# Down weights of the experts issued from GpSimd's queue instead of SyncE's

### Which function is being tuned?

```python
def expert_choice_moe(h, w_router, w_gate, w_up, w_down):
    B, L, D = h.shape                                   # 1, 512, 1024
    cap = EC_CAPACITY * L // N_EXPERTS                  # 64
    aff = jax.nn.softmax(h.astype(F32) @ w_router.astype(F32), axis=-1)
    gate, idx = lax.top_k(aff.transpose(0, 2, 1), cap)
    xs = jax.vmap(lambda hb, ib: hb[ib])(h, idx)
    a = jnp.einsum('becd,edf->becf', xs, w_gate)        # w_gate 16 x 1024 x 2048
    b = jnp.einsum('becd,edf->becf', xs, w_up)
    y = jnp.einsum('becf,efd->becd', jax.nn.silu(a) * b, w_down)
    y = y * gate.astype(y.dtype)[..., None]
    return jax.vmap(lambda yb, ib: jnp.zeros((L, D), yb.dtype).at[ib.reshape(-1)].add(
        yb.reshape(-1, D)))(y, idx)
```

### What was edited?

SyncE's list keeps the gate and up transfers. GpSimd issues the down transfers: the first two behind the same semaphore as before, and the others behind `y_part`, after the weighing of the choice of that expert.

```diff
             def expert_chunk(e, c):
                 s = 3 * (c % 2)
                 sp.dma_start(mslot[s], g_v[e, c]).then_inc(S(f"ew_in{s}"), 16)
                 sp.dma_start(mslot[s + 1], u_v[e, c]).then_inc(S(f"ew_in{s + 1}"), 16)
 
-            def expert_down(e, c):
-                s = 3 * (c % 2) + 2
-                sp.dma_start(mslot[s], d_v[e, c]).then_inc(S(f"ew_in{s}"), 16)
-
             sp.wait_ge(S("out1_filled"), 8)
             for c in range(2):
                 expert_chunk(0, c)
-                expert_down(0, c)
-
-            def refill(e, steps):
-
-                for kind, c in steps:
-                    if kind == "u":
-                        sp.wait_ge(S("ab_filled"), e * NFC + (c + 1))
-                        expert_chunk(e + (c + 2) // NFC, (c + 2) % NFC)
-                    else:
-                        sp.wait_ge(S("y_part"), e * NFC + (c + 1))
-                        expert_down(e + (c + 2) // NFC, (c + 2) % NFC)
+
+            def refill(e, chunks):
+
+                for c in chunks:
+                    sp.wait_ge(S("ab_filled"), e * NFC + (c + 1))
+                    expert_chunk(e + (c + 2) // NFC, (c + 2) % NFC)
 
             with sp.Fori(0, NE - 1) as e:
-                refill(e, (("u", 0), ("u", 1), ("d", 0), ("u", 2), ("d", 1), ("u", 3), ("d", 2), ("d", 3)))
-            refill(NE - 1, (("u", 0), ("u", 1), ("d", 0), ("d", 1)))
+                refill(e, range(NFC))
+            refill(NE - 1, range(2))
...
             pool.dma_start(iota, A["iota"].partition_broadcast(P)).then_inc(S("wr_in"), 16)
+            pool.wait_ge(S("out1_filled"), 8)
+            for c in range(2):
+                pool.dma_start(mslot[3 * c + 2], A["w_down"][0, c]).then_inc(S(f"ew_in{3 * c + 2}"), 16)
             pool.wait_ge(S("h2_made"), NT)
...
+            def expert_down(e, c):
+                s = 3 * (c % 2) + 2
+                pool.dma_start(mslot[s], A["w_down"][e, c]).then_inc(S(f"ew_in{s}"), 16)
+
+            def refill_down(e, chunks):
+
+                for c in chunks:
+                    pool.wait_ge(S("y_part"), e * NFC + (c + 1))
+                    expert_down(e + (c + 2) // NFC, (c + 2) % NFC)
+
             weigh_choice(0)
             pool.wait_ge(S("onehot_made"), 2 * NT)
-            with pool.Fori(1, NE) as e:
+            refill_down(0, range(NFC))
+            with pool.Fori(1, NE - 1) as e:
                 pool.wait_ge(S("gt_filled"), e)
                 weigh_choice(e)
+                refill_down(e, range(NFC))
+            pool.wait_ge(S("gt_filled"), NE - 1)
+            weigh_choice(NE - 1)
+            refill_down(NE - 1, range(2))
             second_pool(pool)
```

More of the change, by code:

```diff
@@ L1356, in _ @@
                 chunk(c)
-            g_v, u_v, d_v = A["w_gate"], A["w_up"], A["w_down"]
+            g_v, u_v = A["w_gate"], A["w_up"]
             def expert_chunk(e, c):
```

### Where does the old version spend its time?

The page is one execution under the profiler, slowest core; times in us unless marked ns, Lnnn a source line. Parts: engine busy times, 40 slices in busy tenths (PEclk is TensorE's granted clock), DMA queues, the critical chain, the costliest instruction groups (busy, mean ns, idle before and its releaser), DMA issues.

```text
span 2441.7 us, 27224 instructions
## 1 busy us (share of the span) xinstructions
PE 2291.5 (94%) x11570; PEld 1395.7 (57%) x11570; DVE 601.6 (25%) x924; ACT 466.4 (19%) x735; POOL 123.3 (5%) x141
## 2 busy tenths in 40 slices
PE   6999696999999999999999798999999989999997
PEld 2444545555555555555555444566554458887866
DVE  3203414011111111111111336411342142224212
ACT  1212410111111111111110314132230032223121
POOL 3420000000000000000000000121000000000000
PEclk9999896999999999999999899999999989999999
DMA  8212014999999999999998211000112112123220
GB/s 182 104 37 105 2 63 198 428 427 429 429 428 429 428 429 429 428 428 429 428 429 356 91 69 52 35 35 35 52 52 84 54 69 96 76 103 121 104 86 35
DMA packets 46617, 506.18 MB, mean 207 GB/s; under 512 B 6608, under 2 KB 6736, under 8 KB 11360
## 3 DMA queue, kind: packets, MB, share of 16 engines
q1 hardware_dynamic: 43984, 498.23, 50.0%
q0 software_dynamic: 2576, 7.14, 1.3%
HBM read 502.43 MB, written 2.10 MB: 207 GB/s over the span
## 4 chain that ended last, share of the span: by engine, by line
PE 82%; DMA 10%; DVE 4%; ACT 2%; issue 1%; POOL 0%; SPq 0%; DVEq 0%; ACTq 0%
PE bank L1726 15%; DMA arena<-in_w_down_dram 9%; PE bank L1747 8%; PE bank L1713 5%; PE bank L1521 5%; PE bank L593 5%; PE bank L475 3%; PE bank L723 3%; PE bank L724 3%; PE bank L725 3%; PE bank L500 3%; PE bank L775 2%; PE bank L1667 2%; PE bank L707 2%; PE bank L694 2%; PE bank L748 2%
## 5 line engine op out<-in xcount | busy, mean ns | idle before, releaser
L1726 PE MATMUL bank<-arena 128*64 128x256 f32 x4096 | 454.2, 381 | 0.7 <-issue 0.7
L1726 PEld LDWEIGHTS bank<-arena 128*64 128x64 f32 x4096 | 292.7, 137 | 165.5 <-issue 25.5
L1747 PE MATMUL bank<-arena 128*64 128x512 f32 x1024 | 233.7, 598 | 8.0 <-DMA arena<-in_w_down_dram 7.3
L2024 DVE TENSOR_TENSOR arena<-arena,bank 128x256 f32<-128x256 f32 x64 | 26.9, 421 | 503.6 <-ACT arena L2171 503.6
L1747 PEld LDWEIGHTS bank<-arena 128*64 128x64 f32 x1024 | 71.4, 138 | 136.8 <-issue 123.0
L723 PE MATMUL bank<-input_rounded,weight_rest 128*128 128x512 f32 x352 | 140.8, 400 | 4.9 <-DVE weight_rest L1024 4.9
L724 PE MATMUL bank<-input_rest,weight_rounded 128*128 128x512 f32 x352 | 140.8, 400 | 0.0
L725 PE MATMUL bank<-input_rounded,weight_rounded 128*128 128x512 f32 x352 | 138.6, 394 | 0.0
L1704 PE MATMUL bank<-arena 128*128 (+1 forms) x1024 | 122.7, 283 | 1.3 <-issue 1.3
L1704 PEld LDWEIGHTS bank<-arena 128*128 128x128 f32 x1024 | 122.1, 201 | 1.4 <-issue 1.4
L1713 PE MATMUL bank<-arena 128*128 128x512 f32 x256 | 121.3, 606 | 0.8 <-issue 0.8
(11 more groups left out here) (392 smaller groups left out, 2579.6 us busy)
## 6 DMA issues: line engine op xcount, KB each, us to landing
arena<-in_w_gate_dram SPq DMA_DIRECT2D x64, 2048.0 KB, 14.4
arena<-in_w_up_dram SPq DMA_DIRECT2D x64, 2048.0 KB, 18.9
arena<-in_w_down_dram SPq DMA_DIRECT2D x64, 2048.0 KB, 18.9
arena<-in_wpack_dram SPq DMA_DIRECT2D x83, 1024.0 KB, 4.9
arena<-in_xT_dram SPq DMA_DIRECT2D x2, 1024.0 KB, 9.8
arena<-in_x_dram SPq DMA_DIRECT2D x1, 2048.0 KB, 9.0
out_dram<-arena SPq DMA_DIRECT2D x4, 512.0 KB, 2.7
arena<-in_rpbw_dram POOLq DMA_DIRECT2D x16, 96.0 KB, 24.6
```

The source lines that it names most:

```text
L1726: last = mm(ab[64 * half:64 * half + 64, 256 * which:256 * which + 256], xsT[:, k, :], w[:, k, 256 * half:256 * half + 256], start=k == 0, ...
L1747: last = mm(bank[4 + n][64 * half:64 * half + 64, :], hidT[c % 2][:, P * t + 64 * half:P * t + 64 * half + 64], w[:, 2 * half + t, 512 * n ...
```

### How long did it take before?

| | before |
|---|---|
| median of 3 runs | 2443.93 us (2442.13 to 2444.78) |
| profiled execution, its own time | 2443.5 us |
| its span in the trace | 2441.7 us |
| granted TensorE clock, mean | 0.969 of full speed |
| TensorE busy (PE) | 2291.5 us, 94% |
| GpSimd busy (POOL) | 123.3 us, 5% |
| queue of SyncE (q1, hardware_dynamic) | 43,984 packets, 498.23 MB |
| queue of GpSimd (q0, software_dynamic) | 2,576 packets, 7.14 MB |
| first to last issue of a down weight | 356.6 to 1324.6 us |

### What was predicted before the run?

The prediction took the full DMA engines (428 GB/s, 58.8 us of transfers per expert) to set the expert stage's period, with TensorE nearly full too. It summed 2443.9 + 5.5 us of stall to about 2449.5 us, between 2438 and 2468.

### Did it help?

Run time stayed within half a per cent, up by 0.5%.

| | before | after |
|---|---|---|
| median of 13 runs each | 2443.23 us (2439.42 to 2444.78) | 2454.9 us (2446.26 to 2462.97) |
| ratio | | 1.005, 95% interval 1.0037 to 1.0063 |
| profiled execution, its own time | 2443.5 us | 2459.01 us |
| its span | 2441.7 us | 2457.3 us |
| expert stage, first gate matmul to the end of the last `down` | 930.33 us | 945.66 us |

The kernel became 11.7 us slower, and its times lie further apart. In the profiled pair all of the difference lies in the expert stage: 15.33 us there, against 15.5 us between the two executions' own times. The first block is the stage's row of the view by stretch before; the second has the stage's row after and two shorter stretches within it. The columns are those of the earlier trace rows.

What follows compares the result with a forecast made beforehand.

Steps and rivals of the forecast that it cites:

- SyncE's list runs in the order in which TensorE gives its slots back, so a second queue frees no transfer that was held up: Expert stage: no gate or up transfer stands behind a down wait that could be passed; that part of the change removes nothing.
- The two queues share the engines evenly: Expert stage, shown by no row: a down lands earlier, gate and up weights in flight later by up to 4.9 us.
- An up chunk lacks the room, and TensorE stalls once for about 5.5 us: The up chunk issued at 1009.43 lacks room for all the delay; TensorE stalls a little over one transfer, about 5.5 us.
- The stall is paid about once, since the engines never run dry: TensorE's later releases restore the room, so about 5.5 us is paid about once, not in each of 16 experts.
- The 7.3 us that TensorE waited for downs are not won back, since no bytes go away: Expert stage: the 7.3 us of waits for down weights do not come back, as the bytes moved stay the same.
- GpSimd has room for the issuing: Expert stage: GpSimd's own work is 1.2 us per expert, leaving room to issue the down transfers.
- The one term of the sum: TensorE's stall for up weights in the expert stage, about 5.5 us, added to 2443.9 us.
- the stall that returns: A way to much slower: TensorE's stall comes back with every expert; no chance of its own given.
- GpSimd's transfers did not move less efficiently: A way to much slower: GpSimd's transfers move less efficiently; no size or chance of its own given.
- two queues did not feed the engines more tightly: Strongest opposite way: tighter feeding, 58.3 us per expert, ending near 2437 us; faster by over 0.2% had 0.14.

### Why was the prediction right, and where its size was off?

The main cause: from a queue of its own a down overtakes gate and up weights that were issued before it and are needed sooner. The DMA engines were already full (428 GB/s at a busy share of 1.01), so what one transfer gains another loses. In the traced execution TensorE waited for up weights 14 times, 17.5 us in all, where before it had waited 12 times for down weights, 7.3 us. Three runs show that the order is the cause, and neither GpSimd nor a second queue as such:

- With the downs issued from ScalarE instead of GpSimd the kernel took 2456.27 us, 1.0058 of the kernel before (interval 1.0039 to 1.0077), as slow as the change (2454.9 us, 1.005).
- With all weights issued from GpSimd in one queue in the old order it took 2445.06 us, 1.0008 of the kernel before (0.9998 to 1.0017).
- With the downs still on GpSimd's queue, but an expert's first down held until the second gate chunk of that expert had landed, and in the first and the last expert the third down held behind the fourth gate chunk, it took 2445.16 us, 1.0005 of before (0.9995 to 1.0015), so the second queue as such cost no more than about 0.15%. Its traced stage was 933.88 us, against 945.66 us with the change and 930.33 us before. The other downs still overtook (downs landed in 14.0 us by median, with the change in 14.1 us): overtaking cost time only where the weights that were passed had none to spare.

The steps of the prediction, one by one:

- *SyncE's list runs in the order in which TensorE gives its slots back, so a second queue frees no transfer that was held up:* right. Before, TensorE never waited for gate or up weights, so there was nothing to win by issuing them past a down.
- *The two queues share the engines evenly:* supposed, and nearly so. With both queues at work they had 51.7% and 48.5% of the engines, together 427 GB/s. The Trainium skill, page "DMA: Bandwidth & Descriptors", section "Queues, rings and completion order", says that an engine goes round-robin over the queues that have work; the trace agrees, with those two shares.
- *An up chunk lacks the room, and TensorE stalls once for about 5.5 us:* the mechanism was right, and the wait was 4.38 us. What the sum left out is the clock: after the wait 32 matmuls took 6.42 us instead of 3.67 us, so this stall cost 7.1 us, 4.38 + 2.75. It also left out that the kernel before had a stall of 3.9 us in the same expert, which went: a wait of 2.37 us for a down, and 16 matmuls in 5.15 us instead of 3.65 us. So the first expert became only 3.40 us longer, 61.37 us against 57.97 us.
- *The stall is paid about once, since the engines never run dry:* this is the step that failed. The later experts, put at nothing, cost 11.93 of the 15.33 us, most of it in the third to the fifth and the eighth to the tenth. A late TensorE gives its slots back late; where the engines then have nothing to do, that time is lost. Their busy share fell to 0.79 in a stretch of 10 us, and from 480 to 1,290 us they moved 422 GB/s, before 428. With only each next expert's first down held behind that expert's second gate chunk they moved 427 GB/s there, the stage took 936.75 us, and the waits in the middle experts were about 0.3 us. By the medians that run is less clear (1.0033, interval 1.0021 to 1.0046, against 1.005, interval 1.0037 to 1.0063).
- *The 7.3 us that TensorE waited for downs are not won back, since no bytes go away:* right in effect. The down waits went, and the up waits took their place.
- *GpSimd has room for the issuing:* right. With 192 transfers to issue it was busy for 116.75 us of a stage of 931.33 us, and the time was that of before.

So the direction held, and 2454.9 us lies within 2438 to 2468 us; slower by over 0.2%, which came, had been given 0.45. The one term of the sum was mis-sized: 5.5 us against 11.7 us by the medians. That the time still fell into the range owes something to its width of 30 us, for the stall that was reckoned with is 3.40 us of the 15.33 us in the traced pair. Of the other ways that were named, the stall that returns came in part. GpSimd's transfers did not move less efficiently (428 GB/s with all weights issued from it), and two queues did not feed the engines more tightly (427 GB/s).

Not settled: why the changed kernel's times are spread over 16.7 us. Those of the kernel before lie within 5.4 us beside it, and within 6.0 to 10.5 us beside the other runs. Only one execution of the changed kernel was traced. Nor is it settled why the lower clock followed some waits and not others.

### What carries over to other kernels?

Where the DMA engines are full and one queue issues in the order of need, do not count on a second queue for more bytes per second: here it was 427 GB/s with two and 428 with one. It changes the order of service, and a transfer that had no hurry can take about half of the engines (here 48.5%) from one that had. Look for the transfer with the least time to spare between landing and use, and for what would be served beside it. Behind a short wait count also the matmuls that may follow at the lower clock (here 1.5 to 2.9 us where the clock fell), ask whether the late releases leave the engines without work in later rounds, and take off what the kernel before already paid in the same place.

### What did the runs show of the hardware?

- A wait of TensorE of a few us was often followed by matmuls at a lower granted clock: with the change 32 of them took 6.42 us after a wait of 4.38 us and 5.36 us after one of 2.75 us, but 3.67 us after 1.86 us. The length of the wait alone does not tell. With the downs on ScalarE's queue they took 5.28 us after a wait of 2.23 us and 3.67 us after one of 2.24 us; with three downs held back in every expert 16 matmuls that take 3.65 us took 5.35 us after a wait of 1.04 us. In that last run TensorE was busy for 24.0 us more with the same work, of 52.4 us lost.
- Who issues did not matter for the rate: one queue moved 428 GB/s from SyncE and 428 GB/s from GpSimd, and two queues together 427 GB/s. The section "Rules for kernel authors" of the Trainium skill's page "DMA: Bandwidth & Descriptors" says that spreading transfers over issuers does not help bandwidth; these runs agree.
